# Weight ring of an eight-core transformer kernel: two neighbouring ring units per transfer

## The chip, the cores and the metric

The kernel runs on all 8 cores of one Trainium2 chip. Each core is given the whole input and all weights, computes the first block up to its feed-forward part for the tokens it needs, and ends with its own 32 of the 256 tokens; the cores exchange nothing. The metric is the device time of the slowest core, in microseconds (us).

Five engines run side by side on a core: PE (TensorE, matrix products), DVE (VectorE), ACT (ScalarE), POOL (GpSimd) and SP (SyncE, which in this kernel only issues transfers). Transfers of all queues are carried by the core's 16 DMA engines.

## The reference

Two transformer blocks follow each other on one sequence of 256 tokens of width 1024, in float32:

```
x = x + hybrid_mixer(rms_norm(x), w_in, conv..., cmp..., w_out, rel_bias)   # conv module and three attentions
x = x + cross_attention(rms_norm(x), mem, xq_w, xkv_w, xo_w)
x = x + swiglu(rms_norm(x), ffn_in_w, ffn_out_w)                            # width 2816
x = rms_norm(x)
proj = rms_norm(x) @ w_in_2 ; x = x + concat(spatial gating, dilated attention) @ w_out_2
x = x + peer(rms_norm(x), w_query_2, sub_keys_2, expert_u_2, expert_v_2)    # 16 of 16384 experts, 8 heads
x = rms_norm(x)
```

Nearly all of it is products with weight matrices that are read once. The kernel must give float32 accuracy, which it reaches with two rounded parts per operand.

## The kernel before, in words

**The ring.** The weights of everything up to the second block's projections are laid out on the host as one array `stream` of 179 units, 128 x 1024 float32 (512 KB) each, in the order in which PE uses them. On the chip they go through a ring of `RING = 4` slots that exists three times: `raw` (as it lands, `ring_raw`), `w_hi` (rounded to PE's fast format, `ring_hi`) and `w_lo` (what the rounding left off, `ring_lo`). Unit u always uses slot u % 4.

**The four steps of a unit.** (1) SP issues the transfer of unit u into `raw` (line L1120). It first waits for `lo_ready`, that is until DVE has finished with unit u-4, the last that was in this slot (line L1119). (2) ACT waits for the landing and for PE to be done with unit u-4, then rounds (function `hi`, line L1261). (3) DVE subtracts, `w_lo = raw - w_hi` (function `lo`, line L1738), and counts up `lo_ready`. (4) PE multiplies with both parts. So a raw slot is free again as soon as step 3 of its unit is over, while `w_hi` and `w_lo` are kept until step 4 is.

**Units used as they are.** Units 0, 1 and 59 to 68 (`RAW`) are multiplied straight from `raw`; there SP waits for PE (`unit_done`) too, and ACT and DVE touch one column only.

**What sets the order.** Every engine has one list of instructions, written out by hand, and works it off in that order. ACT's and DVE's calls `hi_to(n)` and `lo_to(n)` put a unit's rounding and subtraction at fixed places among their other work; an engine that waits for a landing holds up all that stands behind it. SP's list holds almost nothing but the transfers of the ring. POOL issues the other transfers: constants, late weights of the second block (`late`), and the gathers of the experts.

**Stages.** With the unit numbers: memory keys 0 to 5, convolution input 6 to 21, other projections 22 to 58, memory values 59 to 68, mixer output 69 to 84, cross attention 85 to 100, feed-forward 101 to 166, second block's projections 167 to 178. In the feed-forward part 52 units belong to the up stage (two up-projections for each of 22 chunks, with a unit of the first half of the down-projection after every four); 11 of the second half follow. For each up unit DVE also adds two halves of a bank (L2046), scales (L2115) and, for every second, multiplies the gate (L2127); L2131 splits the hidden values, of which PE's L883 and L884 make the down-projection. PE's up-projection is L462 and L464.

Of the kernel before, what the change touches and what calls it, by code (L numbers as in the profile page):

```python
# [26 lines left out]
P = 128  # L27
S = 256
TT = S // P
D = 1024  # L30
KC = D // P
RING = 4
# [31 lines left out]
FIRST, UNITS = {}, 0  # L64
# [19 lines left out]
def build(nc, stream, late_d, eu_d, ev_d, xT_d, memT_d, cols_d, dw_d, onehot_d, relb_d, pos_d, w1_d, w2_d, ident_d,  # L84
          lnv_d, rope_d, rope_own_d, wsT_d, bs_d, lc_d, skT_d, g2_d, fg_d, xr_d, gf_d, perm_d, alike_d, unfold_d, steps_d, out_d):
    ctx = ExitStack()
    with ctx:
        def sb(name, shape, dt=F32):
            return ctx.enter_context(nc.sbuf_tensor(name, shape, dt))

        def sem(name):
            return ctx.enter_context(nc.semaphore(name))

        raw = sb("ring_raw", [P, RING, D])
# [178 lines left out]
        landed = [sem(f"unit_landed{s}") for s in range(RING)]  # L273
        hi_ready = sem("hi_ready")
        zeroed = sem("warm_tile_zeroed")
        lo_ready = sem("lo_ready")
        unit_done = sem("unit_done")
# [113 lines left out]
        RAW = {0, 1} | {U[name] + n for name in ("xkb", "xv", "xv1") for n in range(dict(STAGES)[name])}  # L391
# [9 lines left out]
        def ffn_unit(*key):  # L401
            return U["ffn"] + FFN.index(key)

        def chunk_landed(eng, c):
            if c % HALF_C < HALF_C - 1:
                eng.wait_ge(ffn_chunk, c + 1 - c // HALF_C)
            else:
                eng.wait_ge(unit_done, ffn_unit(("first", "second")[c // HALF_C], FC // 2 - 1) + 1)

        def pwout_unit(kind, n):  # L410
            return U["pwout"] + PWOUT.index((kind, n))
# [27 lines left out]
        def _(pe):  # L439
# [32 lines left out]
                    pe.matmul(bank[b][:, 0:P], act2[:, 0, 0:P], act2[:, 0, 0:P], start=True, stop=True)  # L472

            def raw_unit(u):
                pe.wait_ge(landed[u % RING], 16 * (u // RING + 1))

            def project_raw(u, b, name, columns):
                if u:
# [303 lines left out]
            for kind, n in PWOUT:  # L782
                u = pwout_unit(kind, n)
# [317 lines left out]
            for n in range(PICKS):  # L1101
                slot, landed_at = gather_of("down", n)
# [12 lines left out]
        @block.sync  # L1115
        def _(sp):
            def load(u, slot, guarded):
                if guarded:
                    sp.wait_ge(lo_ready, u - RING + 1)  # L1119
                sp.dma_start(raw[:, slot, :], stream[u]).then_inc(landed[slot], 16)  # L1120

            for k in range(4):
                c = slice(2 * k, 2 * k + 2)
                sp.dma_start(hf[:, c, :], memT_d[:, c, :]).then_inc(mem_in[k], 16)
                if k < 2:
                    half = slice(k * D // 2, (k + 1) * D // 2)
                    sp.dma_start(raw[:, 0, half], stream[0][:, half]).then_inc((first_half_landed, landed[0])[k], 16)
            for u in range(1, RING):
                if u == RING - 1:
                    sp.dma_start(xT, xT_d).then_inc(x_in, 16)  # L1130
                load(u, u, False)
            for u in range(RING, UNITS):
                if u - RING in RAW:
                    sp.wait_ge(unit_done, u - RING + 1)
                load(u, u % RING, True)


            for j in range(GROUPS):
                sp.dma_start(fg_part[j * OWN:(j + 1) * OWN, :], fg_d[:, j * 2 * P:(j + 1) * 2 * P].to_broadcast([OWN, 2 * P])).then_inc(fg_in, 16)


            sp.wait_ge(fin_out, 1)
            sp.dma_start(out_d, fin).then_inc(stored, 16)
            sp.wait_ge(stored, 16)
# [108 lines left out]
        def _(act):  # L1253
            rounded, seq = [0], [0]

            def hi(u, slot):
                act.wait_ge(landed[slot], (u - slot) * (16 // RING) + 16)
                if not isinstance(u, int) or u >= RING:
                    act.wait_ge(unit_done, u - RING + 1)
                n = 1 if isinstance(u, int) and u in RAW else D  # L1260
                act.activation(w_hi[:, slot, 0:n], raw[:, slot, 0:n], ACT.Copy).then_inc(hi_ready, 1)  # L1261
# [1242 lines left out]
```

## Time and profile before

| | |
|---|---|
| median of 3 runs | 741.84 us (737.54, 741.84, 770.3) |
| the profiled execution | 737.45 us |
| its slowest core's span | 735.4 us |
| PE, DVE, ACT, POOL busy | 86%, 76%, 49%, 17% of the span |
| DMA packets | 44027, 157.30 MB, 43584 of them under 8 KB |
| queue of SP (ring and little else) | 26976 packets, 96.22 MB |
| chain that ended last | PE 45%, DVE 18%, DMA 17%, POOL 7%, ACT 6% |

The span runs from the first to the last instruction of the core; some 2 us of the execution lie around it. Times in the rows below are us from the span's start. An engine's busy share is an average over stages that differ; a wait counts only where it holds up the chain that ends last. A matmul's end is modelled, so a PE that reads as fully busy may still be waiting a little.

### The profile page before, as it was taken

Reading aid. Unit: us, or ns where it says so; the run is one execution under the profiler, and the core shown is the slowest. Engines: PE = TensorE matmul, PEld = TensorE weight load, DVE = VectorE, ACT = ScalarE, POOL = GpSimd, SP = SyncE. Lnnn points to the kernel's source line nnn. Section 1 sums busy time; section 2 is a strip of 40 time slices with the busy share of each in tenths; the row PEclk is TensorE's granted clock in tenths of the full one; section 3 lists DMA queues with packets and bytes.
Section 4 is the critical chain, followed back from the end, with each engine's and each line's share of the span. In section 5 each row is a group of like instructions: output and inputs, shape, how many; then the busy total and the mean of one; then the engine's idle time right before and its main releaser. Section 6 shows DMA issues by size and latency. Waiting matters only on the chain.

```text
span 735.4 us, 12240 instructions; the slowest of 8 cores (726.5 to 735.4 us)
## 1 busy us (share of the span) xinstructions
PE 630.3 (86%) x4586; PEld 538.8 (73%) x4586; DVE 558.3 (76%) x1305; ACT 363.9 (49%) x748; POOL 122.3 (17%) x165
## 2 busy tenths in 40 slices
PE   6899999999999999999999999799699985232425
PEld 5899999888888748989899999799698753100001
DVE  2689998999999977877649988698766865774232
ACT  2664544588787546556547555455457552210001
POOL 1020030000000000001100010010000214877640
PEclk8999999999999999999999999999899999555555
DMA  8765698454433347753533888888867958999993
GB/s 226 222 198 172 176 244 281 125 164 137 130 113 111 109 146 215 249 172 118 167 119 123 278 271 235 268 270 292 263 203 230 278 188 297 321 327 324 326 324 141
DMA packets 44027, 157.30 MB, mean 214 GB/s; under 512 B 5440, under 2 KB 5920, under 8 KB 43584
## 3 DMA queue, kind: packets, MB, share of 16 engines
q1 hardware_dynamic: 26976, 96.22, 42.3%
q0 software_dynamic: 16992, 60.29, 25.8%
q8 instruction: 37, 0.61, 0.3%
q14 instruction: 22, 0.18, 0.1%
HBM read 155.28 MB, written 0.16 MB: 211 GB/s over the span
## 4 chain that ended last, share of the span: by engine, by line
PE 45%; DVE 18%; DMA 17%; POOL 7%; ACT 6%; issue 4%; another core or an unknown queue 0%; SPq 0%; DVEq 0%; POOLq 0%; ACTq 0%
DMA ring_raw<-in_stream 12%; DVE ring_lo L1738 8%; POOL arena L1250 7%; PE bank L455 6%; PE bank L456 6%; PE bank L457 6%; DMA arena<-in_ev,arena 5%; PE bank L496 4%; PE bank L883 3%; DVE arena L1814 3%; ACT ring_hi L1261 2%; ACT arena L1406 2%; PE bank L462 2%; PE bank L488 1%; DMA arena<-in_memT 1%
## 5 line engine op out<-in xcount | busy, mean ns | idle before, releaser
L1738 DVE TENSOR_TENSOR ring_lo<-ring_raw,ring_hi 128x1024 fp32r<-128x1024 f32 x167 | 203.2, 1221 | 63.4 <-ACT ring_hi L1261 62.9
L1261 ACT ACTIVATE ring_hi<-ring_raw 128x1024 fp32r<-128x1024 f32 (+1 forms) x179 | 176.5, 995 | 97.4 <-DMA ring_raw<-in_stream 64.1
L455 PE MATMUL bank<-operand_parts,ring_hi 128*128 128x256 f32 (+1 forms) x536 | 156.1, 291 | 2.2 <-DVE ring_lo L1738 1.1
L456 PE MATMUL bank<-operand_parts,ring_hi 128*128 128x256 f32 (+1 forms) x536 | 151.7, 283 | 0.0
L457 PE MATMUL bank<-operand_parts,ring_lo 128*128 128x256 f32 (+1 forms) x536 | 151.4, 283 | 0.0
L462 PE MATMUL bank<-operand_parts,ring_hi 128*128 128x416 f32 x416 | 127.3, 370 | 4.2 <-DVE ring_lo L1738 4.2
L455 PEld LDWEIGHTS bank<-operand_parts,ring_hi 128*128 128x128 f32 x536 | 103.1, 192 | 10.3 <-DVE ring_lo L1738 4.7
L464 PE MATMUL bank<-operand_parts,ring_lo 128*128 128x208 f32 x416 | 107.1, 258 | 0.0
L456 PEld LDWEIGHTS bank<-operand_parts,ring_hi 128*128 128x128 f32 x536 | 103.2, 192 | 0.6 <-issue 0.2
L457 PEld LDWEIGHTS bank<-operand_parts,ring_lo 128*128 128x128 f32 x536 | 103.1, 192 | 0.0
L1814 DVE SCALAR_TENSOR_TENSOR arena<-arena 128x256 f32<-128x256 f32 x240 | 100.9, 478 | 1.5 <-ACT arena L1354 0.7
L1107 PE MATMUL bank<-arena 128*32 128x256 f32 x256 | 34.6, 634 | 68.0 <-DMA arena<-in_ev,arena 56.2
L462 PEld LDWEIGHTS bank<-operand_parts,ring_hi 128*128 128x128 f32 x416 | 78.0, 187 | 6.0 <-DVE ring_lo L1738 5.0
L464 PEld LDWEIGHTS bank<-operand_parts,ring_lo 128*128 128x128 f32 x416 | 79.3, 191 | 0.1
L1107 PEld LDWEIGHTS bank<-arena 128*32 128x32 f32 x256 | 6.4, 140 | 96.0 <-DMA arena<-in_ev,arena 78.3
L2359 DVE CUSTOM_DVE_ANT_0 arena<-arena 128x1024 f32<-128x1024 f32 x32 | 38.9, 1224 | 40.6 <-DMA arena<-in_eu,arena 27.6
L1705 ACT ACTIVATE arena<-arena,second_stats 128x4 f32<-128x4 f32 x8 | 2.4, 298 | 82.2 <-DVE arena L2359 72.6
L1229 POOL DMA_DIRECT2D arena<-in_late x16 | 8.6, 539 | 191.5 <-PE bank L464 133.7
L1406 ACT ACTIVATE arena<-arena,row_max 128x128 f32<-128x128 f32 (+1 forms) x96 | 37.6, 396 | 2.4 <-DVE row_max L1839 2.4
L1250 POOL DMA_INDIRECT arena<-in_eu,arena x32 | 34.1, 1065 | 18.7 <-issue 9.5
L1250 POOL DMA_INDIRECT arena<-in_ev,arena x32 | 34.8, 1087 | 13.0 <-issue 8.8
L883 PE MATMUL bank<-hidden_by_late,ring_hi 128*128 128x416 f32 x96 | 29.3, 367 | 0.0
(395 smaller groups left out, 1083.3 us busy)
## 6 DMA issues: line engine op xcount, KB each, us to landing
ring_raw<-in_stream SPq DMA_DIRECT2D x178, 512.0 KB, 4.8
arena<-in_late POOLq DMA_DIRECT2D x32, 512.0 KB, 7.0
arena<-bias_rows POOLq DMA_DIRECT2D x8, 384.0 KB, 5.0
arena<-in_memT SPq DMA_DIRECT2D x4, 256.0 KB, 8.3
arena<-in_xT SPq DMA_DIRECT2D x1, 1024.0 KB, 13.3
arena<-in_xr POOLq DMA_DIRECT2D x1, 1024.0 KB, 15.6
arena<-in_w POOLq DMA_DIRECT2D x2, 512.0 KB, 19.3
arena<-in_memT POOLq DMA_DIRECT2D x1, 1024.0 KB, 5.7
```

The costliest lines, as they stand in the source:

```text
L455: pe.matmul(out, wh, xh, start=start, stop=False, **kw)
L456: pe.matmul(out, wh, xl, start=False, stop=False, **kw)
L457: return pe.matmul(out, wl, xh, start=False, stop=stop, **kw)
L462: pe.matmul(bank[b][:, 0:2 * N], w_hi[:, slot, c0], own_parts[:, c, :, :].rearrange("p a n -> p (a n)"), start=c == 0, stop=False, skip_gr ...
L464: return pe.matmul(bank[b][:, 0:N], w_lo[:, slot, c0], own_hi[:, c, :], start=False, stop=c == KC - 1, skip_group_check=True)
L883: pe.matmul(bank[c][:, 0:2 * N], w_hi[:, u % RING, n0], hidden(f), start=f == 0, stop=False, skip_group_check=True)
L1107: m = pe.matmul(bank[0][j * OWN:(j + 1) * OWN, 0:2 * P], spread_coef[:, n, :], slots[:, slot, j * 2 * P:(j + 1) * 2 * P], start=False, sto ...
L1250: pool.indirect_dma_start(slots[:, g % SLOTS, :], None, eu_d if kind == "up" else ev_d, bass.IndirectOffsetOnAxis(ap=expert[:, n:n + 1], a ...
L1261: act.activation(w_hi[:, slot, 0:n], raw[:, slot, 0:n], ACT.Copy).then_inc(hi_ready, 1)
L1406: ins = act.activation(v, v, ACT.Exp, bias=mx[:, s, k:k + 1], scale=-1.0, accum_out=sums[:, s, k:k + 1])
L1738: dve.tensor_tensor(w_lo[:, slot, 0:n], raw[:, slot, 0:n], (raw if n == 1 else w_hi)[:, slot, 0:n].bitcast(F32), ALU.subtract)\
L1814: dve.scalar_tensor_tensor(cacc[:, c, :], vconv[:, c, k:k + S], dw[:, c, k:k + 1], cacc[:, c, :], ALU.mult, ALU.add)\
```

## The change

Units 0 to 3 come as before. From unit 4 on, SP issues one transfer for units u and u+1 with u even: 1 MB into two neighbouring raw slots, which in each partition are 8 KB in a row. The host lays the two units out together, so that a partition's 8 KB also lie in a row in memory. Before it, SP waits until DVE has finished with both units that were in the two slots (`lo_ready` at u-2, and `unit_done` where one was of `RAW`). Only the semaphores of slots 0 and 2 count landings from then on; ACT and PE wait for the pair's (`unit_landed`). Unit 178, the last, has no partner and comes alone. No arithmetic changes, and no instruction of PE, ACT, DVE or POOL moves.

```
+        def unit_landed(eng, u):
+            slot = u % RING
+            eng.wait_ge(landed[slot if u < RING else slot - slot % 2], 16 * (u // RING + 1))
...
             def raw_unit(u):
-                pe.wait_ge(landed[u % RING], 16 * (u // RING + 1))
+                unit_landed(pe, u)
...
-            for u in range(RING, UNITS):
-                if u - RING in RAW:
-                    sp.wait_ge(unit_done, u - RING + 1)
-                load(u, u % RING, True)
+            for u in range(RING, UNITS - 1, 2):
+                for v in (u - RING, u + 1 - RING):
+                    if v in RAW:
+                        sp.wait_ge(unit_done, v + 1)
+                sp.wait_ge(lo_ready, u - RING + 2)
+                two = stream[u:u + 2].rearrange("u p d -> (u p d)").rearrange("(p x) -> p x", p=P)
+                sp.dma_start(raw[:, u % RING:u % RING + 2, :].rearrange("p u d -> p (u d)"), two).then_inc(landed[u % RING], 16)
+            if UNITS % 2:
+                load(UNITS - 1, (UNITS - 1) % RING, True)
...
             def hi(u, slot):
-                act.wait_ge(landed[slot], (u - slot) * (16 // RING) + 16)
+                unit_landed(act, u)
...
+    for u in range(RING, UNITS - 1, 2):
+        stream[u:u + 2] = stream[u:u + 2].transpose(1, 0, 2).reshape(2, P, D)
```

SP's list from unit 1 on, before (a row gives line, operation, what is written and read, its size, and the semaphores waited for; `x57` stands for 57 equal rows):

```order
L1120 DMA ring_raw<-in_stream 128x1024 x2
L1130 DMA arena<-in_xT 128x2048
L1120 DMA ring_raw<-in_stream 128x1024
L1120 DMA ring_raw<-in_stream 128x1024 [waits lo_ready,unit_done] x2
L1120 DMA ring_raw<-in_stream 128x1024 [waits lo_ready] x57
L1120 DMA ring_raw<-in_stream 128x1024 [waits lo_ready,unit_done] x10
L1120 DMA ring_raw<-in_stream 128x1024 [waits lo_ready] x106
```

and now:

```order
L1124 DMA ring_raw<-in_stream 128x1024 x2
L1134 DMA arena<-in_xT 128x2048
L1124 DMA ring_raw<-in_stream 128x1024
L1142 DMA ring_raw<-in_stream 128x2048 [waits lo_ready,unit_done]
L1142 DMA ring_raw<-in_stream 128x2048 [waits lo_ready] x28
L1142 DMA ring_raw<-in_stream 128x2048 [waits lo_ready,unit_done] x6
L1142 DMA ring_raw<-in_stream 128x2048 [waits lo_ready] x52
L1124 DMA ring_raw<-in_stream 128x1024 [waits lo_ready]
```

175 guarded transfers of 128 x 1024 have become 87 of 128 x 2048 and one of 128 x 1024.

ACT's list at the start, where unit 4 and unit 5 are rounded (L1261) and the squares of x are taken between them (L1341), before:

```order
L1261 ACTIVATE ring_hi<-ring_raw 128x1024 [waits unit_landed3]
L1280 ACTIVATE arena<-bank 128x256 [waits unit_done]
L1261 ACTIVATE ring_hi<-ring_raw 128x1024 [waits unit_done,unit_landed0]
L1280 ACTIVATE arena<-bank 128x256 [waits unit_done]
L1341 ACTIVATE arena<-arena 128x2048 [waits x_in]
L1261 ACTIVATE ring_hi<-ring_raw 128x1024 [waits unit_done,unit_landed1]
```

and now (line numbers are 9 higher):

```order
L1270 ACTIVATE ring_hi<-ring_raw 128x1024 [waits unit_landed3]
L1289 ACTIVATE arena<-bank 128x256 [waits unit_done]
L1270 ACTIVATE ring_hi<-ring_raw 128x1024 [waits unit_done,unit_landed0]
L1289 ACTIVATE arena<-bank 128x256 [waits unit_done]
L1350 ACTIVATE arena<-arena 128x2048 [waits x_in]
L1270 ACTIVATE ring_hi<-ring_raw 128x1024 [waits unit_done,unit_landed0]
```

The order is the same; unit 5 now waits for the semaphore of slot 0, whose transfer brings both units. In the feed-forward part it is likewise with every unit of an odd number.

## Rows read from the trace of the kernel before

**Rows 1.** Spans and granted clocks of the cores: the slowest core.

```profile
core 4: 735.4 us, clock 0.914
```

**Rows 2.** Windows: busy time by engine (instructions), granted PE clock, DMA share, GB/s.

```profile
core 4: us, PE busy (x) PEld busy (x) DVE busy (x) ACT busy (x) POOL busy (x), PEclk, DMA share, GB/s
60.00:92.00 32.00, 32.00 (x262) 31.45 (x261) 30.25 (x57) 16.02 (x25) 0.00 (x0) 1.00 0.61 178
...
404.00:530.00 126.00, 116.44 (x772) 114.84 (x770) 108.07 (x175) 64.69 (x92) 12.73 (x24) 0.99 0.87 270
530.00:562.00 32.00, 31.71 (x198) 31.11 (x199) 20.92 (x35) 15.34 (x24) 1.07 (x2) 0.94 0.71 230
```

**Rows 3.** Chain that ended last, 404 to 530 us: shares by line.

```profile
by line: DMA ring_raw<-in_stream 52.3%; DVE ring_lo L1738 25.1%; ACT ring_hi L1261 6.8%; DVE arena L2046 4.1%; DVE arena L2115 3.1%; DVE act_out L2127 3.0%; DVE act_out L2046 2.0%; DVE act_out L2115 1.5%; issue 1.2%; DVE hidden_by_late L213
```

**Rows 4.** Waits, 392 to 562 us: engine line, releaser: total us, times, longest.

```profile
PE bank L883 <- DVE operand_parts L2131: 5.8, 1, 5.8
...
PE bank L462 <- DVE ring_lo L1738: 4.2, 3, 2.4
```

**Rows 5.** Groups by line, 404 to 530 us: shapes, count; busy us, mean ns; idle before.

```profile
L1738 DVE TENSOR_TENSOR ring_lo<-ring_raw,ring_hi 128x1024 fp32r<-128x1024 f32 x51 | 62.3, 1221 | 14.3 <-ACT ring_hi L1261 14.3
...
L1261 ACT ACTIVATE ring_hi<-ring_raw 128x1024 fp32r<-128x1024 f32 x51 | 53.3, 1053 | 29.5 <-DMA ring_raw<-in_stream 29.4
```

**Rows 6.** Line L1120 (ring transfers), issued 404 to 530 us.

```profile
L1120 SPq DMA_DIRECT2D ring_raw<-in_stream x51: 327/328/328, 404.0 to 529.9; - x51
...
DMA to landing us min/median/max: 3.5/6.7/10.2
```

**Rows 7.** Line L1120, issued 249 to 262 us (little other traffic).

```profile
DMA to landing us min/median/max: 3.4/3.5/3.7
```

**Rows 8.** Page, DMA issues: size, median us to landing of the 1 MB transfers.

```profile
arena<-in_xr POOLq DMA_DIRECT2D x1, 1024.0 KB, 15.6
arena<-in_memT POOLq DMA_DIRECT2D x1, 1024.0 KB, 5.7
```

**Rows 9.** Line L1229 (512 KB, issued by POOL), 541 to 543 us.

```profile
DMA to landing us min/median/max: 4.5/4.5/4.5
```

**Rows 10.** Timeline of ACT and DVE, 460 to 478 us, around a late landing.

```profile
461.42 1.06 ACT L1261 ACTIVATE ring_hi<-ring_raw 128x1024 fp32r<-128x1024 f32 x1 [4.03 <-DMA ring_raw<-in_stream]
...
462.51 1.23 DVE L1738 TENSOR_TENSOR ring_lo<-ring_raw,ring_hi 128x1024 fp32r<-128x1024 f32 x1 [3.20 <-ACT ring_hi L1261]
...
465.04 1.22 DVE L1738 TENSOR_TENSOR ring_lo<-ring_raw,ring_hi 128x1024 fp32r<-128x1024 f32 x1
```

**Rows 11.** Chain, 14 to 40 us: start, us, what.

```profile
16.44 6.22 DMA ring_raw<-in_stream
...
24.02 1.81 ACT arena L1341
...
28.41 1.15 PE bank L570 x2
```

**Rows 12.** Line L1120, the one transfer issued 20.5 to 21 us (unit 5).

```profile
DMA to landing us min/median/max: 3.9/3.9/3.9
```

**Rows 13.** Chain, 95 to 125 us.

```profile
101.20 12.68 DMA ring_raw<-in_stream
...
118.59 1.14 DVE ring_lo L1738
```

**Rows 14.** Line L1120, issued 281 to 282 us (units 72 and 73).

```profile
DMA to landing us min/median/max: 4.4/5.9/7.3
```

**Rows 15.** Line L1120, issued 578 to 579 us (unit 177).

```profile
DMA to landing us min/median/max: 10.2/10.2/10.2
```

**Rows 16.** Chain, 570 to 600 us.

```profile
587.10 1.14 DVE ring_lo L1738
588.23 0.61 DVE second_stats L2212
...
594.13 0.50 PE bank L544
```

## The prediction

> **What bounds the kernel now.** I read the page first, then the windows, the chain of waits of each stage, and the landing times of the ring's transfers line by line. The slowest core's span is 735.4 us [rows 1]. The page has PE busy for 86% of it, but the stages differ. In the middle of the convolution input PE has no gap and DVE hardly one [rows 2]: there the ring is not the limit. In the up stage of the feed-forward part (404 to 530 us) the DMA engines are busy for 0.87 of the time at 270 GB/s, and PE, DVE and the transfers are all nearly full [rows 2]. There the chain that ends last runs for 52.3% through ring transfers and for 25.1% through DVE's subtraction [rows 3]: landing, rounding, subtraction, next transfer into the same slot, landing. PE itself is held up by this for 5.8 and 4.2 us only [rows 4]; it did 772 products of that window in 116.44 us, 16 a unit, so its own pace is 2.41 us a unit. The ring's pace is read from the transfers: 51 are issued from 404.0 to 529.9 us, 2.52 us a unit [rows 6]. So the ring with four slots just keeps up, and what matters is how long a slot is tied up.
>
> **What the change does to a slot.** No instruction of PE, DVE, ACT or POOL goes or comes, the bytes stay the same, and SP, whose list is nearly empty otherwise, issues 88 instead of 175 transfers. What SP no longer issues is worth nothing, because SP waits for DVE nearly all of its time. There are two new costs. The first unit of a pair is asked for later, when both slots are free, not when its own is. And neither unit can be used before the whole 1 MB has landed. What could be gained is a faster transfer. Call L the time from the issue of a pair to its landing.
>
> *L alone.* With little other traffic 512 KB land 3.5 us after the issue [rows 7]. What a second 512 KB adds: POOL's 1 MB of `in_memT` took 5.7 us and one of its 512 KB loads 4.5 [rows 8, 9], so 1.2 us at least; with busy DMA engines 270 GB/s over a share of 0.87 is 310 GB/s, so 1.7 us. L alone is thus 4.7 to 5.2 us.
>
> *L in the up stage.* Now the median of a single unit is 6.7 us, between 3.5 and 10.2 [rows 6]. At 2.52 us a unit that is 2.7 transfers in flight at once, so much of the 3.2 us above an undisturbed 3.5 is a queue of the ring's own making. The lower bound for a pair is 4.7 (no queue), the upper one 6.7 + 1.7 = 8.4 (the same queue). With two pairs half a cycle apart, the one ahead has nearly landed when the next is issued; that leaves 5.2, and a fifth more bytes from POOL's late weights (one unit's worth for five of the ring), 0.7 us. The spread of landings in the row also says that a transfer ends with the slowest of its pieces, so I add 0.5 and take 6.4, a little under the middle of the bounds.
>
> *The up stage.* After a late landing the rounding starts at 461.42, the first subtraction at 462.51, and the second, behind other work of DVE, ends at 465.04 + 1.22 us: 4.84 us [rows 10]. Over all places in DVE's list, it is the rounding of 1.05 [rows 5], the first subtraction of 1.22, and a step of DVE, 108.07 us over 51 units [rows 2, 5] or 2.12: with hand-overs 4.5 us. A pair of slots is therefore tied up for L + 4.5 us, and four units pass in that time. With L = 6.4 that is 10.9 us against 4 x 2.52 = 10.07 now and 9.6 for PE. The 50 steps are 12.5 such turns: 136.3 us against 125.9, **10.4 us more**. Each us of L is 12.5 us of time. The break-even to the present pace is L = 5.6, and below 5.1 PE alone sets the pace. The bounds give 120.5 us (PE's floor, 5.4 less) and 161 us (35 more). The waits of PE in [rows 4] are not extra to this: they are how the ring's pace reaches PE. The second down stage (530 to 562 us) gives DVE little between the subtractions [rows 2] and has PE's backlog ahead of it, so the ring keeps PE's pace there at L of 5 to 6: nothing.
>
> *The start.* Unit 4 was issued at 16.44 and landed 6.22 us later, at 22.66 [rows 11]. ACT rounds it before it squares x (L1341, at 24.02), DVE sums the squares after that, and PE's sum over columns at 28.41 comes next on the chain. The pair 4, 5 can only be issued when unit 5 was, at 20.8, where it took 3.9 us [rows 12]; with 1.2 to 1.7 more the pair lands at about 26.0, and the whole chain behind it comes **3.4 us later** (2.6 to 4.5, for L of 4.5 to 6.4). Nothing covers it: PE waits in line for that sum.
>
> *Around 100 us.* POOL's 1 MB of `in_xr` and two weight loads pass here (15.6 us for the former, [rows 8]), and the chain goes through one ring landing: issued at 101.20, 12.68 us [rows 13]. That was the second of a pair whose first had been asked for earlier. Now both come together at that time or later, and two subtractions with six taps between them (118.59 is the next one's start) follow where one did: up to 3.5 us and a bit of extra transfer, of which later units get some back. I take **2.5** (0 to 5).
>
> *Mixer output.* Units 72 and 73, issued almost together, land after 4.4 and 7.3 us [rows 14]; the first now has the second's landing and one issue step of delay, where DVE is some 1 to 2 us ahead of PE: **1.5** (0 to 3). In the convolution, attention and memory-value stages ACT reaches a unit long after its landing, as the missing gaps of PE show [rows 2], and 2 to 4 us more for the first of a pair are covered; if that cover is short, DVE's gap of 1.75 us in 32 is the first to go.
>
> *The end of the ring.* Unit 176 had landed early; unit 177, issued at 578.3 among POOL's late weights, took 10.2 us [rows 15]. As a pair both land with the later one, after 588.5. DVE's subtraction of 176 at 587.10 is on the chain, ahead of a normalization (L2212) and PE's product at 594.13 [rows 16]. It moves to about 590.5 to 591.5: **4.0** (1 to 6).
>
> **Sum.** 3.4 + 2.5 + 1.5 + 10.4 + 4.0 = 21.8 us on the profiled execution's own 737.45 us, 759.3 us. That execution is 0.6% below the median shown (741.84 us), so I say 760.
>
> **A rule that speaks against this.** The transfers give no sign that a 1 MB transfer is cheaper than two of 512 KB beyond the one start that they share [rows 6 to 9]. The Trainium skill (DMA: Bandwidth & Descriptors, sections Bandwidth and Anatomy of one DMA) advises to batch transfers to 1 MiB or more, and gives 2.0 us plus bytes over 436 GB/s for one issued by GpSimd; by that, an estimate, a pair would take 4.4 us, the up stage would run at PE's pace, and it would end as in rival B. The 5.7 us of POOL's own 1 MB [rows 8] are 1.3 us above that.
>
> **Rivals.**
> *A: the pairs are covered.* If L in the up stage is 5.1 to 5.6, the ring keeps its pace and only the small places cost. For it: the ring's queue is largely its own, and 4.7 to 5.2 alone is near. Against: 6.7 us at the median now, and DVE's share of 108 in 126 us leaves little to catch up with. Time: 737.45 + 11.4 - 0 to 5 = 744 to 749.
> *B: faster.* Rows of 8 KB, half as many pieces: if that makes L 4.5 in the up stage, under the 5.1 from which PE sets the pace, then PE's waits of 5.8 + 4.2 us [rows 4] go. The start costs 2.6 and the other small places 2 in all: 737.45 - 10.0 + 4.6 = 732. For it speaks only that the stage is limited by landings [rows 3]; against it that 512 KB already take 3.5 undisturbed.
> *C: the queue stays.* If POOL's traffic and the other cores make the 6.7, a pair takes 8.4: 35 us in the up stage, and the small places at their upper bounds (18): 790. For it: landings of 10.2 in the row. Against: the queue must shrink when less is in flight.
> *D: rows still cut into pieces of 4 KB.* Then L has no gain at all, but the pairing costs the same; it lies within the forecast.
>
> **How the numbers follow.** Forecast with D (745 to 778 us around 760, L of 5.7 to 7.3): 0.65. A: 0.22. B: 0.05. C: 0.08. The range from 744 to 780 holds the forecast's own range, A, and leaves out B, most of C and the forecast's tails, under 2 in 10. Two per cent, about what a measurement of this kernel can tell from no change, is 15 us: slower begins at some 755 to 757. A, and nearly a quarter of the forecast, lie under that. Slower 0.58, within 2% 0.38, faster 0.04.
>
> **What would show it.** In the profile after: ring transfers of 1 MB with a median landing of about 6.4 us in the up stage (right from 5.7 to 7.3, wrong under 5.5); DVE's wait for ACT before L1738 and ACT's for landings larger than 14.3 and 29.4 us; the 50 steps of the stage at 2.7 us and more; PE waiting there for L1738 in many places. The sum over columns at 28.4 comes about 3.4 us later, and DVE's subtraction at 587 has a wait ahead of it. The prediction would be wrong if landings in the up stage fell under 5.1 us, or if PE's lead there took up the delays.

## The result, and the profile after

The changed kernel took 779.33 us (median of 4 runs, 777.3 to 794.29) against 742.73 for the kernel before on the same chip. The ratio is 1.0513, 95% interval 1.0452 to 1.0574: **slower by 5%**. The profiled execution took 778.7 us; its slowest core, again core 4, has a span of 776.6 us, 41.2 more than before [rows 1]. Comparisons leave out executions in which some cores ran at a lower granted clock than the others; for two of the experiments below no ratio is left by that, and one stage of the first (e_ffn_single) and one execution of the second (e_bothwait) are read.

The page after: DMA packets, the chain's shares by engine and line, the two costliest groups (line, engine, operation, shapes, count; busy us, mean ns; idle before and what ended it), and the ring's transfers (count, size, median us to landing).

```profile
DMA packets 31498, 157.28 MB, mean 203 GB/s; under 512 B 4048, under 2 KB 4528, under 8 KB 19920
...
PE 37%; DMA 22%; DVE 20%; ACT 8%; POOL 8%; issue 4%; SPq 0%; another core or an unknown queue 0%; POOLq 0%; DVEq 0%; ACTq 0%
...
L1747 DVE TENSOR_TENSOR ring_lo<-ring_raw,ring_hi 128x1024 fp32r<-128x1024 f32 x167 | 203.1, 1220 | 95.6 <-ACT ring_hi L1270 95.3
L1270 ACT ACTIVATE ring_hi<-ring_raw 128x1024 fp32r<-128x1024 f32 (+1 forms) x179 | 176.2, 995 | 151.1 <-DMA ring_raw<-in_stream 127.6
...
ring_raw<-in_stream SPq DMA_DIRECT2D x87, 1024.0 KB, 5.3
```

The change does what it says: 87 transfers of 1 MB, and 23,664 fewer packets under 8 KB. The work is the same (a subtraction still takes 1220 ns), but ACT waits 127.6 us for landings, and on the chain PE has fallen from 45 to 37% while the transfers rose from 17 to 22% and DVE from 18 to 20%.

**Where the 41 us went.** PE counts up `unit_done` after each unit. The time of each count, after minus before on core 4 of both, gives this list:

| place (units) | later by | forecast |
|---|---|---|
| start (4, 5) | 4.0 | 3.4 |
| convolution input (12) | 1.7 | 0 |
| around 100 us (32, 33) | 3.4 | 2.5 |
| memory values and mixer (61 to 73) | 11.3 | 1.5, for 72 and 73 |
| up stage (to unit 157) | 16.8 | 10.4 |
| second down stage (165 to 167) | 1.0 | 0 |
| end of the ring (174 to 177) | 3.3 | 4.0 |
| sum | 41.5 | 21.8 |

The up stage after, which lies at 424 to 562 us. First the busy times in two windows (columns as in [rows 2]); then the chain by line; then the pairs' transfers, with the landing times; then the groups of DVE and ACT; then PE's waits from 412 to 596 us.

```profile
424.00:562.00 138.00, 122.25 (x774) 118.22 (x772) 104.95 (x170) 62.57 (x89) 12.80 (x25) 0.98 0.71 236
562.00:596.00 34.00, 29.07 (x173) 28.56 (x174) 20.90 (x29) 15.60 (x22) 1.07 (x2) 0.85 0.61 214
```

```profile
by line: DMA ring_raw<-in_stream 51.9%; DVE ring_lo L1747 25.5%; ACT ring_hi L1270 7.7%; DVE arena L2055 3.3%; DVE act_out L2055 2.6%; DVE arena L2124 2.5%; DVE act_out L2136 2.4%; DVE act_out L2124 1.9%; issue 1.2%; DVE hidden_by_late L214
```

```profile
L1142 SPq DMA_DIRECT2D ring_raw<-in_stream x25: 327/328/328, 424.4 to 559.8; - x25
...
DMA to landing us min/median/max: 4.7/7.0/8.3
```

```profile
L1747 DVE TENSOR_TENSOR ring_lo<-ring_raw,ring_hi 128x1024 fp32r<-128x1024 f32 x50 | 61.1, 1221 | 29.6 <-ACT ring_hi L1270 29.6
...
L1270 ACT ACTIVATE ring_hi<-ring_raw 128x1024 fp32r<-128x1024 f32 x49 | 51.1, 1051 | 46.8 <-DMA ring_raw<-in_stream 46.8
```

```profile
PE bank L466 <- DVE ring_lo L1747: 8.7, 7, 2.5
PE bank L887 <- DVE operand_parts L2140: 6.2, 1, 6.2
PE bank L887 <- DVE ring_lo L1747: 6.0, 5, 2.6
```

The chain goes through the same steps in nearly the same shares as in [rows 3], only more slowly. Its DMA engines were *less* busy, 0.71 against 0.87 [rows 2]: the same bytes took longer, and the time was lost in waiting. The 25 pairs from 424.4 to 559.8 us are 24 steps of 5.64 us, so four units take 11.28 us where they took 10.07 [rows 6]. DVE's wait for ACT rose from 14.3 to 29.6 us, ACT's for landings from 29.4 to 46.8 [rows 5], and PE now waits for DVE's subtraction in many places where [rows 4] has three.

**The memory-value stage.** Here PE multiplies landed weights as they are (`RAW` units), and ACT rounds one column of each for form's sake. First ACT's one-column roundings in the kernel before, 244 to 271 us, those of units 62 and 63 ahead; then the same two after (start, us, what, idle time before and what ended it); then the chain after, 240 to 315 us.

```profile
244.29 0.19 ACT L1261 ACTIVATE ring_hi<-ring_raw 128x1 fp32r<-128x1 f32 x1
...
253.13 0.20 ACT L1261 ACTIVATE ring_hi<-ring_raw 128x1 fp32r<-128x1 f32 x1 [1.79 <-DMA ring_raw<-in_stream]
...
256.53 0.20 ACT L1261 ACTIVATE ring_hi<-ring_raw 128x1 fp32r<-128x1 f32 x1 [2.93 <-DMA ring_raw<-in_stream]
...
270.61 0.20 ACT L1261 ACTIVATE ring_hi<-ring_raw 128x1 fp32r<-128x1 f32 x1 [2.36 <-DMA ring_raw<-in_stream]
```

```profile
263.58 0.20 ACT L1270 ACTIVATE ring_hi<-ring_raw 128x1 fp32r<-128x1 f32 x1 [10.04 <-DMA ring_raw<-in_stream]
...
268.98 0.19 ACT L1270 ACTIVATE ring_hi<-ring_raw 128x1 fp32r<-128x1 f32 x1
```

```profile
254.99 3.67 PE bank L492 x16
258.68 4.88 DMA ring_raw<-in_stream
...
267.18 1.89 ACT arena L1469
269.36 2.78 DVE arena L1823 x7
...
276.75 1.22 PE bank L751 x2
277.97 9.05 PE bank L500 x16
287.07 4.66 DMA ring_raw<-in_stream
```

Before the change unit 62 was asked for at 229.74, as soon as DVE was done with unit 58, and landed 3.4 us later, some 11 us before ACT's rounding at 244.29; unit 63 was asked for at 249.54, when PE had finished unit 59. As a pair both wait for unit 59, which PE finishes at 258.68, and land at 263.56. That is 30 us later for unit 62; 9 of them are the delay that the kernel already has here, 11 are the cover, and 10 are left. ACT, which takes its list in order, stands 10.04 us before the one-column rounding of unit 62. Behind it in its list are the two sigmoids of the gates (L1468, L1469) and then the rounding of unit 63. DVE has its one-column subtractions of units 62 and 63 between the last taps of the convolution (L1823, eight at a time), so the taps wait for these roundings, PE's sum over the convolution (L751) for the last tap, and PE is late by 7.3 us at unit 64. With the transfer at 287.07 the same happens to units 68 and 69.

**Start, around 100 us, end.** From three stretches of the chain after:

```profile
20.21 5.99 DMA ring_raw<-in_stream
...
27.55 1.81 ACT arena L1350
...
31.93 1.19 PE bank L574 x2
```

```profile
106.95 12.61 DMA ring_raw<-in_stream
119.58 1.06 ACT ring_hi L1270
```

```profile
616.49 10.88 DMA ring_raw<-in_stream
627.40 1.06 ACT ring_hi L1270
628.49 1.24 DVE ring_lo L1747
```

These are the three landings of [rows 11], [rows 13] and [rows 15], each now a pair's. PE's sum over columns starts at 31.93, 3.5 us after the 28.41 of [rows 11].

At unit 12, in the convolution input, the chain after goes through the landing of the pair 12, 13, then through DVE's subtraction and taps to its product of L1813, for which PE waits 1.9 us; before the change PE had no such wait there:

```profile
47.87 6.89 DMA ring_raw<-in_stream
...
60.11 0.43 DVE arena L1813
...
60.67 0.36 PE bank L459
```

### The profile page after: what moved, and what is told of

It reads as the page before. It is cut to its first block, busy times and chain, and to the rows that moved or that the text cites. A ratio compares the mean times of both kernels' runs of the same rounds, so it can differ in the third digit from the quotient of the medians.

```text
span 776.6 us, 12148 instructions; the slowest of 8 cores (762.3 to 776.6 us)
## 1 busy us (share of the span) xinstructions
PE 646.7 (83%) x4586; PEld 547.8 (71%) x4586; DVE 559.0 (72%) x1305; ACT 363.3 (47%) x748; POOL 125.5 (16%) x165
## 4 chain that ended last, share of the span: by engine, by line
PE 37%; DMA 22%; DVE 20%; ACT 8%; POOL 8%; issue 4%; SPq 0%; another core or an unknown queue 0%; POOLq 0%; DVEq 0%; ACTq 0%
DMA ring_raw<-in_stream 18%; DVE ring_lo L1747 9%; POOL arena L1259 7%; PE bank L459 5%; PE bank L460 5%; PE bank L461 5%; DMA arena<-in_ev,arena 4%; DVE arena L1823 4%; ACT ring_hi L1270 3%; PE bank L466 1%; PE bank L492 1%; ACT arena L1415 1%; PE bank L500 1%; PE bank L665 1%; PE bank L548 1%
## 5 line engine op out<-in xcount | busy, mean ns | idle before, releaser
L1747 DVE TENSOR_TENSOR ring_lo<-ring_raw,ring_hi 128x1024 fp32r<-128x1024 f32 x167 | 203.1, 1220 | 95.6 <-ACT ring_hi L1270 95.3
L1270 ACT ACTIVATE ring_hi<-ring_raw 128x1024 fp32r<-128x1024 f32 (+1 forms) x179 | 176.2, 995 | 151.1 <-DMA ring_raw<-in_stream 127.6
L466 PE MATMUL bank<-operand_parts,ring_hi 128*128 128x416 f32 x416 | 129.6, 375 | 8.7 <-DVE ring_lo L1747 8.7
L459 PEld LDWEIGHTS bank<-operand_parts,ring_hi 128*128 128x128 f32 x536 | 104.1, 194 | 18.3 <-DVE ring_lo L1747 13.3
L460 PEld LDWEIGHTS bank<-operand_parts,ring_hi 128*128 128x128 f32 x536 | 104.3, 195 | 0.3
L461 PEld LDWEIGHTS bank<-operand_parts,ring_lo 128*128 128x128 f32 x536 | 104.1, 194 | 0.0
L1823 DVE SCALAR_TENSOR_TENSOR arena<-arena 128x256 f32<-128x256 f32 x240 | 100.8, 476 | 1.5 <-ACT arena L1363 0.9
L466 PEld LDWEIGHTS bank<-operand_parts,ring_hi 128*128 128x128 f32 x416 | 78.9, 190 | 11.9 <-DVE ring_lo L1747 10.5
L468 PEld LDWEIGHTS bank<-operand_parts,ring_lo 128*128 128x128 f32 x416 | 80.4, 193 | 0.0
L1714 ACT ACTIVATE arena<-arena,second_stats 128x4 f32<-128x4 f32 x8 | 2.4, 298 | 81.3 <-DVE arena L2368 48.4
L1259 POOL DMA_INDIRECT arena<-in_ev,arena x32 | 38.1, 1192 | 12.1 <-issue 9.1
L1259 POOL DMA_INDIRECT arena<-in_eu,arena x32 | 34.1, 1065 | 18.7 <-issue 9.5
L887 PE MATMUL bank<-hidden_by_late,ring_hi 128*128 128x416 f32 x96 | 31.7, 389 | 3.2 <-DVE ring_lo L1747 3.2
## 6 DMA issues: line engine op xcount, KB each, us to landing
ring_raw<-in_stream SPq DMA_DIRECT2D x4, 512.0 KB, 11.6
```

The lines of the kernel that those rows point to most:

```text
L459: pe.matmul(out, wh, xh, start=start, stop=False, **kw)
L460: pe.matmul(out, wh, xl, start=False, stop=False, **kw)
L461: return pe.matmul(out, wl, xh, start=False, stop=stop, **kw)
L466: pe.matmul(bank[b][:, 0:2 * N], w_hi[:, slot, c0], own_parts[:, c, :, :].rearrange("p a n -> p (a n)"), start=c == 0, stop=False, skip_gr ...
L468: return pe.matmul(bank[b][:, 0:N], w_lo[:, slot, c0], own_hi[:, c, :], start=False, stop=c == KC - 1, skip_group_check=True)
L1259: pool.indirect_dma_start(slots[:, g % SLOTS, :], None, eu_d if kind == "up" else ev_d, bass.IndirectOffsetOnAxis(ap=expert[:, n:n + 1], a ...
```

## The experiments

The theory: what costs is how long slots are tied up. A pair is asked for when both its slots are free, and lands as a whole; with four slots there are only two pairs, so nothing bridges the gap. The main rival: the transfer of 1 MB in rows of 8 KB is itself slow or in the way. The table has the stages of every kernel from PE's `unit_done`, mean of its eight cores in the profiled execution, us between the counts named. The runs were made on several chips, so whole kernels are compared by the last column, the ratio to the kernel before on the same chip, with its interval. (There the kernel before took 737.75 us for e_raw_single, e_raw_free, e_ffn_single and e_mix5, 740.61 for e_single5 and the two of experiment 9, and 741.77 for the others.)

| kernel | to 4 | 4-31 | 31-61 | 61-73 | 73-106 | up, 106-154 | 154-164 | 164-178 | time, us | ratio |
|---|---|---|---|---|---|---|---|---|---|---|
| before | 32.8 | 80.7 | 142.8 | 39.2 | 108.9 | 117.5 | 31.0 | 43.8 | 742.73 | 1 |
| changed | 36.3 | 81.6 | 145.3 | 50.3 | 109.7 | 132.9 | 32.4 | 48.2 | 779.33 | 1.0513 (1.0452-1.0574) |
| e_raw_single | 34.8 | 81.8 | 145.1 | 39.2 | 109.4 | 133.4 | 32.9 | 48.5 | 766.56 | 1.0372 (1.0330-1.0414) |
| e_raw_free | 35.3 | 81.3 | 145.5 | 41.5 | 110.2 | 133.6 | 32.9 | 47.6 | 768.71 | 1.0410 (1.0370-1.0450) |
| e_ffn_single | 35.2 | 81.5 | 145.1 | 52.0 | 118.1 | 116.0 | 32.7 | 49.3 | 772.66 | none |
| e_late_issue | 34.1 | 80.8 | 146.3 | 47.5 | 108.9 | 123.6 | 33.4 | 45.6 | 766.26 | 1.0317 (1.0263-1.0372) |
| e_bothwait | 35.6 | 81.8 | 145.5 | 45.9 | 108.9 | 129.8 | 33.0 | 45.5 | 771.3 (one execution) | none |
| e_rows4k | 36.1 | 81.3 | 148.4 | 50.6 | 110.2 | 134.0 | 33.5 | 50.5 | 787.66 | 1.0620 (1.0566-1.0674) |
| e_late_off | 36.0 | 81.5 | 146.1 | 50.3 | 109.7 | 120.0 | 39.6 | 54.0 | 779.52 | 1.0520 (1.0474-1.0565) |
| e_mix5 | 31.9 | 81.8 | 141.5 | 39.6 | 108.8 | 115.7 | 28.1 | 43.8 | 737.47 | 0.9984 (0.9957-1.0011) |
| e_single5 | 33.0 | 80.6 | 141.5 | 39.2 | 108.9 | 115.6 | 25.6 | 43.8 | 730.23 | 0.9864 (0.9843-0.9884) |
| e_mix5_pace | 32.7 | 81.5 | 141.5 | 39.4 | 108.8 | 117.7 | 28.1 | 44.0 | 739.56 | 0.9978 (0.9951-1.0004) |
| e_single5_pace | 33.1 | 80.6 | 141.5 | 39.2 | 108.8 | 115.7 | 26.5 | 44.0 | 731.32 | 0.9873 (0.9845-0.9902) |

**1. Single units in the memory-value stage alone** (e_raw_single). Every unit knows whether it is one of a pair; the order and the slots stay.

```
-for u in range(RING, UNITS - 1, 2):                    # all in pairs
+PAIRED = [u for u in range(RING, UNITS - 1, 2) if not 58 <= u < 74]
```

> The changed kernel with units 58 to 73 (the memory-value stage and its neighbours) loaded one by one again, 512 KB each as before; all other units from the fourth on in pairs. Theory 1 (a pair is asked for only when both slots are free, and ACT, which takes its list in order, stands before the late landing): the 7.3 us at unit 64 and the 3 to 4 us at units 69 and 70 go, the shift of the up stage stays at about 17 us: 768 us, 11 less than the changed kernel. Rival (the stage has slack of its own, and the delay only shows up there first; what is saved is lost again in the feed-forward part): 776 to 779 us.

Measured: 766.56 us, ratio 1.0372, 1.4 points less than the changed kernel. Units 61 to 73 take 39.2 us again, to a tenth what they took before, and the up stage keeps its 133 us. So the 11 us belong to this stage, and nothing later gives them back.

**2. ACT and DVE freed from those landings** (e_raw_free).

```
-unit_landed(act, u)
+if not (isinstance(u, int) and u >= RING and u in RAW):
+    unit_landed(act, u)
 ...
-act.activation(w_hi[:, slot, 0:n], raw[:, slot, 0:n], ACT.Copy)
+act.activation(w_hi[:, slot, 0:n], eps[:, 0:1] if n == 1 and u >= RING else raw[:, slot, 0:n], ACT.Copy)
```

(DVE's one-column subtraction likewise reads `eps`.)

> The changed kernel with all pairs, but ACT's and DVE's one-column pieces of the units that PE uses unsplit (58 and later) read a constant in place of the landed weights, so that neither engine waits for those landings; PE waits for them itself as before. Theory 1 (the loss of the memory-value stage is ACT standing in its list before a landing that it does not need): most of the 11 us there goes, 768 to 771 us. Rival (PE itself waits for the late pair, whichever way ACT goes): 777 to 780 us, and the shift at units 64 to 70 stays at 11 us.

ACT around its one-column rounding of unit 62 in this kernel, 251 to 258 us (core 5, the slowest here; the unit landed at 262.07):

```profile
251.66 0.38 ACT L1437 ACTIVATE arena<-bank 128x256 f32<-128x256 f32 x1 [0.34 <-PE bank L461]
251.94 0.19 ACT L1271 ACTIVATE ring_hi<-eps 128x1 fp32r<-128x1 f32 x1
...
255.27 1.91 ACT L1469 ACTIVATE arena<-arena 128x2048 f32<-128x2048 f32 x1
```

Measured: 768.71 us, ratio 1.0410. The sigmoids (L1469, L1470 here) start at 255.27, 7 us before that landing, and unit 64 is on time: units 61 to 66 take 18.03 us on all eight cores, as before, against 24 to 25.5 in the changed kernel. Of the 11 us, 9 come back. PE itself was never short of these weights for long; an engine that stood before a landing which it did not need was the cause. The 2 us left are the pair 68, 69, of which unit 69 is a unit that must be rounded.

**3. Single units in the up stage alone** (e_ffn_single): as 1, with `not 104 <= u <= 158`.

> The changed kernel with units 104 to 158 (the up stage of the feed-forward part) loaded one by one, all others in pairs. Theory 1 (two pairs in a ring of four slots cannot keep the up stage's pace): the shift of 17 us over that stage goes, 763 us; the shifts at the start, in the memory-value stage and at the end stay. Rival (1 MB transfers load the DMA engines in a way that delays everything, and the up stage only suffers most): less than half of it comes back, 771 us or more.

Only the stage is read: 116.0 us against 132.9 and 117.5. The other places are as late as in the changed kernel, but for units 73 to 106, where four cores took 125.1 us and which are not read, for the reason given with the result. The whole loss of the up stage is its own pairs'.

**4. The later issue without the larger transfer** (e_late_issue).

```
-sp.dma_start(raw[:, u % RING:u % RING + 2, :]..., two).then_inc(landed[u % RING], 16)
+for v in (u, u + 1):
+    sp.dma_start(raw[:, v % RING, :], stream[v]).then_inc(landed[v % RING], 16)
```

> The changed kernel's order of issue without its transfer: two transfers of 512 KB with rows of 4 KB, issued one after the other when both slots are free, each with its own landing. Theory 1, in two parts: the later issue costs, and so does the landing of both halves together. The first unit now lands 1 to 1.5 us earlier than a pair does, the second when the pair did. Up stage (48 units from unit 106 to 154, 132.8 us in the changed kernel against 117 before, mean of the cores): a turn of four units is L + 4.7 us with L of 6.0 to 6.6 for a pair; with the first half 1.2 us earlier DVE can start earlier, so about 9.9 a turn, 119 us; memory-value stage: units 61 to 73 50 us against 39.1 before, since the issue at unit_done 59 stays. In all 760 to 765 us. Rival (the transfer's size and its 8 KB rows cost, not the later issue): 745 us or less. Rival (all of it is the later issue): 772 us and more.

**5. The landing of both without the later issue** (e_bothwait): issue as before the change, and

```
 def unit_landed(eng, u):
     eng.wait_ge(landed[slot of u], count of u)
+    if u >= RING: the same for the other unit of its pair
```

> The kernel before, each unit asked for as early as its own slot is free, but whoever reads a unit (from the fifth on) waits for the landings of both units of its pair. Theory 1: this keeps the earlier issue and adds only the wait for the second half. In the up stage the first unit of a pair then waits for a transfer issued 2 us after its own: a turn of four units is tied up from the second unit's issue, about as long as in the changed kernel less the 1.2 us that a second 512 KB adds: 755 to 770 us; memory-value stage nearly as late as in the changed kernel (the second unit's slot is the late one there). Rival (what costs is that the first unit is asked for late): within 8 us of before, 746 us or less.

Experiment 4 took 766.26 us, ratio 1.0317; of experiment 5 the profiled execution took 771.3 us. The late issue alone, with transfers of 512 KB in the old form, gives 3.2 of the 5.1 points. In the up stage it costs 6.1 us of the 15.4, and in units 61 to 73 8.3 of the 11.1. The wait for both alone costs 12.3 and 6.7. Each by itself does more than half of the harm somewhere, and they do not add up: what counts is the time from the moment when a unit can be asked for to the moment when it can be used, and either lengthens it. Both expectations were low: 760 to 765 for experiment 4 (119 us in the up stage, measured 123.6) and 755 to 770 for experiment 5.

**6. One transfer, rows of 4 KB** (e_rows4k).

```
-two = stream[u:u + 2].rearrange("u p d -> (u p d)").rearrange("(p x) -> p x", p=P)
+two = stream[u:u + 2].rearrange("u p d -> p u d")      # and the weights in the old order
```

> The changed kernel with the weights in the old order: one transfer of 1 MB for two units, but its rows are two pieces of 4 KB. Theory 1 (what costs is the pairing, not the form of the rows): within 4 us of the changed kernel, 772 to 782 us, with the same landings of 6.0 to 6.6 us in the up stage. Rival (rows of 8 KB land sooner, which the pairing's cost hides): landings about 0.5 us longer and 6 us more in the up stage, 783 us and more. Rival (rows of 8 KB land later, since an engine's pieces are longer): 770 us and less.

Its pairs landed, in the memory-value stage (259 to 288 us) and in the up stage, after

```profile
DMA to landing us min/median/max: 4.8/4.9/4.9
...
DMA to landing us min/median/max: 4.8/6.5/10.7
```

against, in the changed kernel's memory-value stage,

```profile
DMA to landing us min/median/max: 4.7/4.8/4.9
```

Measured: 787.66 us, ratio 1.0620, outside what the theory allowed. Rows of 8 KB are thus probably a gain in themselves, of about 1%; the two intervals still touch (1.0566 and 1.0574). The landing differs by 0.1 us where nothing else passes and in the up stage by 0.05 us in the mean of the cores (6.39 and 6.34). The stages that differ most are 31 to 61 (148.4 against 145.3) and 164 to 178 (50.5 against 48.2), and there the landings do differ, beside POOL's loads: the pair 32, 33, next to `in_xr`, landed after 14.4 us in rows of 4 KB and after 11.5 in rows of 8 KB (mean of the cores), the pair 176, 177, among the late weights, after 12.7 and 10.4. So the first rival has the time right and the place wrong, for it put the gain into the up stage; the second, that longer rows land later, falls.

**7. POOL's late weights out of the up stage** (e_late_off).

```
-pool.wait_ge(unit_done, U["ffn"] + 5 * n + 5 if n < 10 else LAST_LATE[n - 10])
+pool.wait_ge(unit_done, U["ffn"] + 52 + n // 2 if n < 10 else LAST_LATE[n - 10])
```

> The changed kernel with the ten late weights of 512 KB that POOL loads during the up stage asked for near its end (between units 156 and 161) instead. What comes after the up stage will be late, so only that stage is read: 48 units from 106 to 154, 132.8 us in the changed kernel, 117 before, PE's own pace 115.4. Theory 1 (a turn of four units is the pair's landing plus 4.7 us, and the landing of 6.0 to 6.6 holds a queue behind POOL's loads): landings fall to 4.8 to 5.2 us, a turn to 9.6 to 9.9, the stage to 116 to 120 us. Rival (the landing is long through the ring's own two pairs and the other cores): landings stay above 5.8, the stage above 126 us.

The pairs in its up stage, 427 to 547 us:

```profile
L1142 SPq DMA_DIRECT2D ring_raw<-in_stream x24: 327/328/328, 427.1 to 540.1; - x24
...
DMA to landing us min/median/max: 4.7/5.1/7.2
```

Over the cores the mean landing fell from 6.34 to 5.22 us, the turn of four units from 11.02 to 9.95 and the stage from 132.9 to 120.0 us. The difference of turn and landing is 4.68 and 4.73 us: the turn is the landing and a fixed 4.7 us, as the theory has it, and a us of landing is a us of turn. (The weights were issued after 153 to 158 units, a little earlier than the expectation says; they hold up what follows, 154 to 178, by about as much.)

**8. Five slots** (e_mix5 with two pairs and a single, e_single5 with singles): the landed weights get a fifth slot of 512 KB, the rounded ones and the remainders keep four.

```
-raw = sb("ring_raw", [P, RING, D])
+raw = sb("ring_raw", [P, 5, D])      # slots u % 5; pairs for u % 5 in (0, 2), or none
```

> A ring of five slots for the landed weights (the rounded and the remainder rings keep four): slots 0,1 and 2,3 are loaded in pairs of 1 MB with rows of 8 KB, slot 4 alone, so that five units come in three transfers. Theory 1 (what costs is slots tied up, not the size of the transfer): a pair of slots may be tied up for five units of 2.4 us, 12.0 us, more than the 10.9 to 11.7 of the changed kernel, so the up stage runs at PE's pace, and unit 4 comes with the first loads: 735 to 748 us. Rival (a 1 MB transfer itself costs, by landing late and holding up the others): the up stage still loses 8 us or more, 758 us and more.

> The kernel before with five slots for the landed weights and single units of 512 KB (no pairs). Theory 1 (the up stage is limited by how long slots are tied up, and five of them are enough for PE's pace): 48 units of the up stage in 115.4 to 116.5 us against 117.5 before, the rest as before: 733 to 739 us, as with two pairs and a single in five slots. Rival (pairs with rows of 8 KB are worth something once the slots suffice): 4 us or more slower than the five slots with pairs.

With pairs 737.47 us, level with the kernel before; with singles 730.23, ratio 0.9864 (0.9843 to 0.9884). e_single5 is **faster than both kernels**, though by less than 2% against the kernel before, and below its expectation of 733 to 739. Its up stage, 393 to 510 us, on its slowest core: windows (columns as above), landings, PE's wait for a subtraction (390 to 560 us), the chain by line.

```profile
393.00:510.00 117.00, 116.83 (x778) 116.08 (x778) 109.59 (x174) 67.12 (x94) 13.04 (x25) 1.00 0.93 277
```

```profile
DMA to landing us min/median/max: 4.0/6.5/9.3
```

```profile
PE bank L476 <- DVE ring_lo L1762: 0.2, 1, 0.2
```

```profile
by line: PE bank L476 54.8%; PE bank L478 25.6%; PE bank L897 12.5%; PE bank L898 5.9%; DVE ring_lo L1762 1.0%; ACT ring_hi L1285 0.9%; issue 0.1%; ACTq L1281 0.0%
```

A transfer takes as long to land as in [rows 6] (6.5 against 6.7 us), and yet PE makes up 98.8% of the chain, where ring transfers had 52%: one more slot covers the landing, and a shorter landing is not needed. The pairs in five slots reach PE's pace in the up stage too (115.7 us), against the rival, for 1 MB in rows of 8 KB costs nothing there as long as slots suffice. The changed kernel's delays at the start, around 100 us, in the memory-value stage and at the end of the ring are gone too (31.9, 141.5, 39.6 and 43.8 us). In the time of the slowest core the pairs in five slots stay 7 to 9 us behind the singles; in the mean of the cores it is 1.2 us from unit 4 to 31, and 28.1 against 25.6 us, up to 32.9 on one core, from 154 to 164, where the pair 157, 158 takes 11.6 us on that core beside loads of POOL. The expectation had the two level; the rival of e_single5, that rows of 8 KB pay once the slots suffice, had them the other way round, and falls.

**9. POOL's late weights a little earlier, with five slots** (e_mix5_pace, e_single5_pace): `U["ffn"] + 4 * n + 5` in the line of 7.

> Five slots with two pairs and a single, and POOL's ten late weights of 512 KB asked for every four units of the up stage instead of every five, so that the last of them are past before the down stage begins, where the cores that end last lose 4 to 8 us between units 154 and 164 behind a landing of 11 us. Theory 1 (a pair of slots may be tied up for 12 us, so the up stage can take more traffic): the up stage keeps 115.4 to 117 us, units 154 to 164 fall from 25 to 33 us to 25 to 29, and the time by 2 to 6 us: 732 to 736 us. Rival (the late weights cost wherever they pass): the up stage becomes longer by what the down stage gains, no change.

> Five slots with single units and POOL's late weights every four units, as in the run with pairs. Theory 1: the same as that run within 3 us, 731 to 736 us. Rival (single units ask for a landing each and leave more room between POOL's loads): 3 us or more faster than with pairs.

Ratios 0.9978 and 0.9873: no change from the same kernels without it. With pairs the up stage grew by 2.0 us and the down stage gained nothing (28.1); the rival was right that these loads cost wherever they pass. With singles the two are 1.1 us apart. The singles are 8 us ahead of the pairs here too, on the same chip: the pairs lie above the 732 to 736 us of the theory, and the second run came out as its rival had it, though whether for the rival's reason was not tested.

## Why the prediction came out as it did

The sign and the mechanism of the largest term were right; 21.8 us were forecast, 41 came, and 760 us stood for 779. Two steps failed: the delays of the memory-value stage were held to be covered, where 11.3 us were lost (and 1.7 at unit 12), and the up stage's term was too small by 6.4 us. That 779 lies just inside the stated range, which ended at 780, is luck: the range was made wide for longer landings, not for the stage that was left out. By its steps:

- **What bounds the kernel.** Right in the up stage: the time that slots are tied up. Experiment 8 shows it from the other side: a fifth slot and the wait is gone, at the same landing time.
- **The shorter list of SP is worth nothing, and the rows of 8 KB have no term.** The list: nothing shows a gain. The rows: rival D (still pieces of 4 KB) is out, by the page's packets; experiment 6 puts the gain of the rows at about 1%, which the forecast did not have.
- **L alone, 4.7 to 5.2.** Right: 4.7 to 4.9 us where nothing else passes, 5.1 at the median in experiment 7.
- **L in the up stage, 6.4, and the turn, L + 4.5.** The mechanism was right, the size a little short on the core that counts. Over all cores L was 6.34 and the turn L + 4.7. The parts of L fit as well: 5.22 without POOL's loads (experiment 7) for the forecast's 5.2, and 1.12 through these loads for its 0.7 and 0.5, the sum in part by luck, as the 0.5 was added for another reason. On core 4, the slowest, L was 6.6 in the mean (7.0 at the median) and the rest of the turn 4.65, so the turn became 11.28 instead of 10.9, and 12 turns cost 14.5 us; with a late pair at the stage's end it was 16.8 for 10.4. The term was mis-sized by 6.4 us.
- **"In the convolution, attention and memory-value stages ACT reaches a unit long after its landing ... covered."** This step failed, and it is the larger part of the miss: 11.3 us at the memory values, 1.7 at unit 12. The trace of before said so: three of ACT's one-column roundings there began at the very landing, after waits of 1.79, 2.93 and 2.36 us (first fence of the memory-value stage above). PE's gaplessness in [rows 2] was read in the window of 60 to 92 us and carried over to a stage that was not looked at. And the loss is not "2 to 4 us more for the first of a pair": the former owners of the slots of units 62 and 63 finish 20 us apart (229.74 and 249.54 us are the two issues before the change), so the first is asked for 20 us later, against a cover of 11, and an engine in order passes the rest on to work that has nothing to do with it (experiment 2).
- **Mixer output, units 72 and 73, 1.5.** Nothing separate was seen; the stage had been delayed before it.
- **Start, around 100 us, end of the ring** (3.4, 2.5, 4.0). Measured 4.0, 3.4 and 3.3, each at the landing that was named. These were read from the chain; no experiment has them alone.
- **The rule that speaks for the change.** The Trainium skill (DMA: Bandwidth & Descriptors, section Bandwidth) says to batch transfers to 1 MiB or more. The runs agree that the bytes move no worse in 1 MB: 4.8 us for a pair against 3.5 for one of 512 KB [rows 7]. The estimate of 4.4 us for a pair, which the prediction works out from the same page of the Trainium skill (section Anatomy of one DMA), lay 0.3 to 0.5 under what was measured undisturbed and 1.9 under the 6.3 of the up stage, and the stage fell behind PE's pace. The runs show too where it doesn't help: in a ring of four slots it doubles the piece in which slots are given back, and 5% are lost; and with five slots the singles are still faster.
- **Rivals.** A and B needed landings under 5.6 us in the up stage; they were 6.3 in the mean of the cores. C's price (790) was nearer to the time than the forecast, but its cause was not: the landing on core 4 was 7.0 us at the median, not 8.4, and the rest of the loss came from a stage that C does not name.

## What to carry to other kernels

A larger transfer is paid in slots: before pairing, divide the time that a pair of slots is tied up (issue to landing, and on to the last reader) by the units that pass meanwhile, and compare that with the time that the consumer takes for one unit; where it is longer, a further slot is worth more than a larger transfer. For every pair, look up when the two former owners of its slots finish: where they are far apart, the first unit is asked for later by that whole distance, whatever the transfer costs. And whoever claims that a wait is covered must read that stage's own waits, those of in-order engines above all, because one wait for something not needed holds up the whole list behind it.

## What the runs showed of the hardware

- Where little else passed, a transfer of 1 MB landed after 4.8 us in rows of 8 KB and 4.9 in rows of 4 KB, and one of 512 KB after 3.5. Beside POOL's loads around 100 us the rows made a difference: 11.5 us in rows of 8 KB, 14.4 in rows of 4 KB (mean of the cores, one execution of each).
- Landing time and pace are separate things: e_single5 ran the up stage at PE's pace with landings of 6.5 us at the median and 9.3 at most and DMA engines busy for 0.93 of the time at 277 GB/s, while the changed kernel fell behind with the DMA engines at 0.71 and 236 GB/s.
- Ten loads of 512 KB by POOL, spread over the up stage, put 1.1 us on the mean landing of a pair there (6.34 with them, 5.22 without).
